# One-column matmuls that carry TensorE's bank waits in an eight-core RWKV-7 decoder layer

## The chip, the cores and the metric

The kernel runs on 8 cores of one Trainium2 chip, one prompt sequence and 16 sample tokens to a core, with no exchange between the cores. The metric is the device time of the slowest core, in microseconds.

## The reference

One decoder layer: RMSNorm, an input projection, a pooling mixer beside an RWKV-7 mixer, an output projection, and a squared-ReLU MLP.

```python
def _layer(x, S0, shift_prev, pool_buf, pos0, ...):
    h = _rmsnorm(x, norm1_g)
    proj = h @ w_in                                    # 1024 -> 2304
    pool_out, new_pool = _pool_mixer(proj[..., :POOL_W], ...)
    rwkv_out, new_S, new_shift = _rwkv7_mixer(proj[..., POOL_W:], ...)
    mix = concatenate([pool_out, rwkv_out], -1) @ w_out
    x = x + mix
    h2 = _rmsnorm(x, norm2_g)
    return x + square(relu(h2 @ w_up)) @ w_down, ...   # 1024 -> 4096 -> 1024

# inside _rwkv7_mixer, 8 heads of 64, over 2048 tokens:
def step(S, inp):
    r_t, w_t, k_t, v_t, aa_t, bb_t = inp
    sa = einsum('bhvk,bhk->bhv', S, aa_t)
    S = S * w_t[:, :, None, :] + sa[..., None] * bb_t[:, :, None, :] + v_t[..., None] * k_t[:, :, None, :]
    return S, einsum('bhvk,bhk->bhv', S, r_t)
```

## The kernel before

The 2048 tokens are worked off in tiles of 128 and steps of 256. The recurrence is done in chunks of 64 tokens: a triangular inverse by repeated squaring (`neu`, six levels for each tile), then three short dependent products for each chunk (`x`, `sa`, `m`). Each engine has a list of pieces in a fixed order, in which pieces of several tiles are interleaved, and the engines meet through semaphores. TensorE fills eight PSUM banks in turn; a fill waits for the bank to be emptied (`plan.before(key)`) and for its operands. Where a fill has both waits, the bank's is an instruction of its own (`open_in`) ahead of the first matmul, which carries the other; where it has one, the first matmul carries it (`freed` or `ready`). The MLP runs last, from about 620 us on.

Of the kernel before, what the change touches and what calls it, by code (L numbers as in the profile page):

```python
# [186 lines left out]
def build_program():  # L187
# [18 lines left out]
    with es:  # L206
        M = Mem(nc)
        PS = [es.enter_context(nc.psum_tensor(f"ps{i}", [128, 512], F32)) for i in range(8)]
# [17 lines left out]
        identb = cb("ident")  # L226
# [28 lines left out]
        hT = M.alloc("hT", [128, 8, ST + 1], BF16)  # L255
# [141 lines left out]
        DVE_H0 = steps("dve_h0", ["h0"]); DVE_NORM = steps("dve_norm", ["hT"])  # L397
# [86 lines left out]
        for slot in range(-1, NTILE + 1):  # L484
            st = (slot + 3) // 2
# [395 lines left out]
        for p in ORDER:  # L881
            kind, i = p[0], p[1]
# [221 lines left out]


        def tensor_program(pe):
            def open_in(plan, key):

                if plan.before(key) is not None:
                    pe.wait_ge(*plan.before(key))  # L1110
                return plan.bank(key)

            def freed(first, ins, plan, key):

                if first and plan.before(key) is not None:
                    ins._wait_ge(*plan.before(key))
                return ins

            def ready(first, ins, signal):

                return ins._wait_ge(*signal) if first else ins
# [3 lines left out]
            for p in ORDER:  # L1125
# [94 lines left out]
                elif kind == "ts":  # L1220
                    st, m = i // 14, i % 14
                    j = (12, 13)[m] if m < 2 else 4 * ((m - 2) % 3) + (m - 2) // 3
                    if m == 0:
                        pe.wait_ge(*DVE_NORM.at(2 * st + 1, "hT"))
                        if st == 0:
                            pe.wait_ge(*POOL_MIX.at(0, "h0"))
                        else:
                            pe.wait_ge(*DVE_H0.at(st - 1, "h0"))
                    if st == 0 and (m == 0 or m >= 2 and (m - 2) // 3 % 2 == 0):

                        pe.wait_ge(*DVE_WI.at(0 if m == 0 else 1 + (m - 2) % 3 + (m - 2) // 6 * 3, "c"))
                    pb = PS[B.bank(p)]
                    for c in range(8):
                        o = pe.matmul(pb[:, 0:ST + 1], lhsT=WIN[:, c, 512 + j * 128:512 + (j + 1) * 128], rhs=hT[:, c, :], start=(c == 0), stop=(c == 7))  # L1234
                        freed(c == 0, o, B, p)
                    o.then_inc(PE_TS.sem, 1)
                elif kind == "sig":
                    hp = i % 4
                    if i == 0:
                        pe.wait_ge(*DVE_WL.at(0, "l12b"))  # L1240
                    if hp == 0:
                        pe.wait_ge(*ACT_LORA.at(i // 4, "th")); pe.wait_ge(*DVE_LORA.at(i // 4, "zc"))
                    pb = PS[B.bank(p)]
                    for k in range(2):
                        o = pe.matmul(pb[:, k * ST:(k + 1) * ST], lhsT=L12P[:, k, hp * 128:(hp + 1) * 128], rhs=z12b[:, :], start=True, stop=True)
                        freed(k == 0, o, B, p)
                    o.then_inc(PE_SIG.sem, 1)
                elif kind == "kk":
                    if i == 0:
# [48 lines left out]
                elif kind == "neu":  # L1298
# [12 lines left out]
                    if lv < 5:  # L1311
# [7 lines left out]
                                    freed(e == 0 and hl == 0, o, B, (p, "l"))  # L1319
                        o.then_inc(PE_NL.sem, 1)  # L1320
                    if lv:
                        if lv == 5:
                            pe.wait_ge(*operands)
                        pb = PS[open_in(B, (p, "q"))]
                        for e in range(8):
                            for hl, pr in enumerate(half):
                                o = pe.matmul(pb[pr, e * CH:(e + 1) * CH], lhsT=lw[pr, e, :], rhs=QB[i % 2][pr, e, :], start=True, stop=True)  # L1327
                                ready(e == 0 and hl == 0, o, POOL_Q.at(i, "q") if lv == 1 else DVE_NQ.at(i, f"q{lv - 1}"))
                        o.then_inc(PE_NQ.sem, 1)
                elif kind == "x":  # L1330
                    ti, c, st = i // 2, i % 2, i // 4
                    cs = slice((ti % 2) * 128 + c * CH, (ti % 2) * 128 + (c + 1) * CH)
                    if c == 0:
                        pe.wait_ge(*ACT_TR.at(ti, "v1"))

                    pb = PS[B.bank(p)]
                    for hp in range(4):
                        for hl, pr in enumerate(half):
                            o = pe.matmul(pb[pr, hp * VW:(hp + 1) * VW], lhsT=ART[st % 2][pr, hp, 0, cs], rhs=Mb[i % 2][pr, hp, :], start=True, stop=False)
                            ready(hp == 0 and hl == 0, o, DVE_REC.at(i - 1, "mb") if i else POOL_MIX.at(0, "all"))  # L1340
                        for hl, pr in enumerate(half):
                            o = pe.matmul(pb[pr, hp * VW:(hp + 1) * VW], lhsT=KA[ti % 2][pr, 0, c * 4 + hp, :], rhs=VT[ti % 2][pr, c * 4 + hp, :], start=False, stop=True)
                            ready(c == 0 and hp == 0 and hl == 0, o, DVE_A.at(ti, "ka1"))
                    o.then_inc(PE_REC.sem, 1)
                elif kind == "sa":
                    ti, c = i // 2, i % 2
                    if c == 0:
                        pe.wait_ge(*DVE_NQ.at(ti, "q5"))
                    pb = PS[B.bank(p)]
                    for hp in range(4):  # L1350
                        for hl, pr in enumerate(half):
                            o = pe.matmul(pb[pr, hp * VW:(hp + 1) * VW], lhsT=QB[ti % 2][pr, c * 4 + hp, :], rhs=Xb[i % 2][pr, hp, :], start=True, stop=True)
                            ready(hp == 0 and hl == 0, o, ACT_REC.at(i, "x"))
                    o.then_inc(PE_REC.sem, 1)
                elif kind == "m":
                    ti, c, st = i // 2, i % 2, i // 4
                    cs = slice((ti % 2) * 128 + c * CH, (ti % 2) * 128 + (c + 1) * CH)
                    if c == 0:
                        pe.wait_ge(*DVE_TR.at(ti, "bk"))
                    pb = PS[B.bank(p)]  # L1360
                    for hp in range(4):
                        e = c * 4 + hp
                        for hl, pr in enumerate(half):
                            o = pe.matmul(pb[pr, hp * VW:(hp + 1) * VW], lhsT=BK[ti % 2][pr, 0, e, :], rhs=SAb[i % 2][pr, hp, :], start=True, stop=False)
                            ready(hp == 0 and hl == 0, o, ACT_REC.at(i, "sa"))
                        for pr in half:
                            o = pe.matmul(pb[pr, hp * VW:(hp + 1) * VW], lhsT=BK[ti % 2][pr, 1, e, :], rhs=VT[ti % 2][pr, e, :], start=False, stop=True)
                    o.then_inc(PE_REC.sem, 1)
# [12 lines left out]
                elif kind == "gbn":  # L1381
                    if i == 0:
                        pe.wait_ge(*DVE_WL.at(0, "rko3"))
                    if i % 2 == 0:
                        pe.wait_ge(*POOL_PRE.at(4 * (i // 2) + 3, "rkb"))
                    pb = PS[B.bank(p)]
                    for hp in range(4):
                        o = pe.matmul(pb[:, hp * 128:(hp + 1) * 128], lhsT=RKO[:, hp, :], rhs=RKB[(i // 2) % 2][:, hp, (i % 2) * 128:(i % 2 + 1) * 128], start=True, stop=True)
                        freed(hp == 0, o, B, p)
                    o.then_inc(PE_BN.sem, 1)  # L1390
                elif kind == "gvar":
                    pb = PS[open_in(B, p)]
# [1 line left out]
                elif kind == "gfin":  # L1394
                    if i == 0:
                        pe.wait_ge(*DVE_WL.at(0, "glo"))
                    if i % 2 == 0:
                        pe.wait_ge(*ACT_LORA.at(i // 2, "sgz"))
                    pb = PS[B.bank(p)]
                    for hp in range(4):  # L1400
                        o = pe.matmul(pb[:, hp * 128:(hp + 1) * 128], lhsT=GLO[:, hp * 128:(hp + 1) * 128], rhs=sgzb[(i // 2) % 3][:, (i % 2) * 128:(i % 2 + 1) * 128], start=True, stop=True)
                        freed(hp == 0, o, B, p)
                    o.then_inc(PE_GATE.sem, 1)
                elif kind == "out":
                    c0 = (i % 2) * 128
                    if i == 0:
                        pe.wait_ge(*DVE_WO.at(7, "c"))
                    if i % 2 == 0:
                        pe.wait_ge(*ACT_MIXP.at(i // 2, "m1"))
                    for dh in range(2):  # L1410
                        pb = PS[B.bank((p, dh))]
                        for c in range(8):
                            w = mixP[(i // 2) % 3][:, c, c0:c0 + 128] if c < 4 else mixT[i % 2][:, c - 4, :]
                            o = pe.matmul(pb[:, :], lhsT=w, rhs=WOUT[:, c, dh * 512:(dh + 1) * 512], start=(c == 0), stop=(c == 7))  # L1414
                            freed(c == 0, o, B, (p, dh))
                            ready(dh == 0 and c == 4, o, DVE_FIN.at(i, "g3"))
                        o.then_inc(PE_OUT.sem, 1)
                elif kind == "h2":
# [645 lines left out]
```

## Time and profile before

| | |
|---|---|
| time, median of 3 runs | 1027.19 us (1027.15 to 1028.63) |
| span of the profiled execution, slowest core | 1030.4 us |
| spans of the eight cores | 1017.9 to 1030.4 us |
| TensorE matmuls busy | 915.3 us (89%), 11747 records |
| TensorE weight loads busy | 535.6 us (52%), 11824 records |
| VectorE / ScalarE / GpSimd busy | 638.2 / 532.5 / 182.4 us |
| chain that ended last | PE 65%, DVE 12%, ACT 9%, issue 7%, DMA 6% |

PE is TensorE's matmul side, PEld its weight loads, DVE VectorE, ACT ScalarE. Matmuls are pipelined, and the duration of one is longer than the distance to the next, so distances are read from the starts. In the chain, "issue" is time in which an engine waited for nothing that the profile shows.

### The profile page before, as it was taken

How to read it: one execution, taken by the hardware profiler on the slowest of the kernel's cores; microseconds unless marked ns; L12 is line 12 of the kernel's file. 1: busy time of each engine (PE TensorE's matmuls, PEld its weight loads, DVE VectorE, ACT ScalarE, POOL GpSimd, SP SyncE). 2: the span in 40 equal slices, each digit the busy share in tenths (PEclk: the TensorE clock that was granted, in tenths of full speed). 3: DMA queues.
4: the chain of work that ended last, by engine and by line, in shares of the span. 5: the costliest groups of instructions: out<-in, count | busy, mean ns of one | idle time of the engine just before them, and what ended most of it. 6: DMA issues, size and time to landing. Idle time of an engine off the chain costs nothing.

```text
span 1030.4 us, 28721 instructions; the slowest of 8 cores (1017.9 to 1030.4 us)
## 1 busy us (share of the span) xinstructions
PE 915.3 (89%) x11747; PEld 535.6 (52%) x11824; DVE 638.2 (62%) x1306; ACT 532.5 (52%) x1094; POOL 182.4 (18%) x247
## 2 busy tenths in 40 slices
PE   2579798998987999998778899999999999999997
PEld 1346565675665766665455445444444444445443
DVE  3784988998899888988665454343324433323466
ACT  2567977787785878786455422411131122223255
POOL 0230434444435424333010000000000000000000
PEclk9779999999999999999888999999999999999999
DMA  8843222212004221032455832531132211100124
GB/s 242 235 154 126 66 76 82 94 64 85 23 24 145 74 74 44 3 98 79 151 166 183 253 115 69 182 104 42 62 123 77 87 42 41 41 21 2 62 85 183
DMA packets 38315, 99.94 MB, mean 97 GB/s; under 512 B 5372, under 2 KB 15514, under 8 KB 38170
## 3 DMA queue, kind: packets, MB, share of 16 engines
q1 hardware_dynamic: 38186, 98.11, 29.7%
q8 instruction: 94, 1.54, 0.6%
q14 instruction: 35, 0.29, 0.1%
HBM read 78.71 MB, written 19.85 MB: 96 GB/s over the span
## 4 chain that ended last, share of the span: by engine, by line
PE 65%; DVE 12%; ACT 9%; issue 7%; DMA 6%; SPq 1%; DVEq 0%; ACTq 0%
PE ps L1453 21%; PE ps L1433 20%; PE ps L1234 5%; PE ps L1414 3%; DMA stgm<-w_down 3%; PE ps L1191 3%; DMA stgw<-w_in 1%; PE ps L1393 1%; DVE WIN L1540 1%; DVE UB L1597 1%; DMA stgp<-g_lora_up 1%; PE ps L1327 1%; PE ps L1252 1%; ACT LW L1859 1%; PE ps L1315 1%
## 5 line engine op out<-in xcount | busy, mean ns | idle before, releaser
L1433 PE MATMUL ps<-H2T,WUP 128*128 128x512 bf16 x997 | 226.9, 379 | 1.6 <-issue 0.2
L1453 PE MATMUL ps<-WDN,actT 128*128 128x512 bf16 x1003 | 225.8, 379 | 2.7 <-ACT WDN L1788 1.6
L1890 ACT ACTIVATE rl<-ps 128x512 bf16<-128x512 f32 x128 | 74.3, 594 | 267.5 <-DVE actT L1657 144.5
L1453 PEld LDWEIGHTS ps<-WDN,actT 128*128 128x128 bf16 x1024 | 99.9, 98 | 121.7 <-issue 2.1
L1433 PEld LDWEIGHTS ps<-H2T,WUP 128*128 128x128 bf16 x1024 | 99.4, 98 | 117.7 <-issue 0.6
L1671 DVE SCALAR_TENSOR_TENSOR X<-ps,rs,X 128x512 f32<-128x512 f32 x128 | 93.1, 747 | 92.5 <-PE ps L1453 92.4
L1657 DVE TENSOR_TENSOR actT<-rl 128x512 bf16<-128x512 bf16 x128 | 52.7, 423 | 155.9 <-PE ps L1453 102.1
L1234 PE MATMUL ps<-hT,WIN 128*128 128x257 bf16 x896 | 123.9, 287 | 27.0 <-DVE hT L1510 8.0
L1234 PEld LDWEIGHTS ps<-hT,WIN 128*128 128x128 bf16 x896 | 86.1, 102 | 54.2 <-issue 16.4
L1820 ACT ACTIVATE TMP<-ps,pder 128x256 f32<-128x256 f32 x112 | 51.7, 472 | 50.2 <-PE ps L1234 49.7
L1602 DVE TENSOR_TENSOR QB<-ps,QB 128x512 bf16<-128x512 f32 x80 | 54.7, 683 | 14.8 <-PE ps L1327 14.7
L1788 ACT ACTIVATE WDN<-stgm 128x1024 bf16<-128x1024 f32 x32 | 33.4, 1053 | 43.0 <-DMA stgm<-w_down 43.0
L1983 POOL TENSOR_TENSOR Mf<-Mt,WC 128x260 f32<-128x260 f32 x32 | 26.7, 834 | 152.1 <-DVE Mt L1606 152.1
L1859 ACT ACTIVATE LW<-ps 128x512 bf16<-128x512 f32 x80 | 47.8, 598 | 0.9 <-PE ps L1315 0.9
L1857 ACT ACTIVATE UW<-ps 128x512 bf16<-128x512 f32 x64 | 38.3, 599 | 15.1 <-PE ps L1308 15.1
L1191 PE MATMUL ps<-WIN,hT 128*128 128x512 bf16 x113 | 29.9, 409 | 8.3 <-DVE hT L1510 5.3
L1414 PE MATMUL ps<-WOUT,mixP 128*128 128x512 bf16 x114 | 32.8, 409 | 4.8 <-issue 4.4
L1327 PE MATMUL ps<-QB,LW 64*64 64x64 bf16 x1280 | 34.6, 195 | 1.7 <-DVE QB L1602 0.9
L1414 PE MATMUL ps<-WOUT,mixT 128*128 128x512 bf16 x128 | 35.3, 401 | 0.0
L1949 POOL TENSOR_SCALAR KF<-AS,pcol,pder 128x256 f32<-128x256 f32 x32 | 22.8, 712 | 67.9 <-ACT AS L1834 67.9
L1951 POOL TENSOR_TENSOR KF<-Kb,KF 128x256 f32<-128x256 f32 x32 | 26.7, 835 | 39.2 <-DVE Kb L1535 37.7
L1960 POOL TENSOR_TENSOR KT<-KF,E 128x256 bf16<-128x256 f32 x32 | 25.3, 791 | 36.5 <-ACT E L1844 36.4
(260 smaller groups left out, 1620.9 us busy)
## 6 DMA issues: line engine op xcount, KB each, us to landing
stgm<-w_up SPq DMA_DIRECT2D x32, 512.0 KB, 3.9
stgm<-w_down SPq DMA_DIRECT2D x32, 512.0 KB, 4.2
stgw<-w_in SPq DMA_DIRECT2D x9, 1024.0 KB, 11.2
xin<-x SPq DMA_DIRECT2D x16, 512.0 KB, 4.8
xo<-x SPq DMA_DIRECT2D x16, 512.0 KB, 3.7
x<-xo SPq DMA_DIRECT2D x16, 512.0 KB, 3.0
X<-x SPq DMA_DIRECT2D x16, 512.0 KB, 5.5
y<-X SPq DMA_DIRECT2D x16, 512.0 KB, 2.7
```

Source lines behind the costliest of these rows:

```text
L1191: o = pe.matmul(pb[:, :], lhsT=hT[:, c, 1 + (i % 2) * 128:1 + (i % 2 + 1) * 128], rhs=WIN[:, c, 0:512], start=(c == 0), stop=(c == 7))
L1234: o = pe.matmul(pb[:, 0:ST + 1], lhsT=WIN[:, c, 512 + j * 128:512 + (j + 1) * 128], rhs=hT[:, c, :], start=(c == 0), stop=(c == 7))
L1327: o = pe.matmul(pb[pr, e * CH:(e + 1) * CH], lhsT=lw[pr, e, :], rhs=QB[i % 2][pr, e, :], start=True, stop=True)
L1414: o = pe.matmul(pb[:, :], lhsT=w, rhs=WOUT[:, c, dh * 512:(dh + 1) * 512], start=(c == 0), stop=(c == 7))
L1433: o = pe.matmul(pb[:, :], lhsT=WUP[fb % 2][:, c, fc * 128:(fc + 1) * 128], rhs=H2T[g][:, c, :], start=(c == 0), stop=(c == 7))
L1453: o = pe.matmul(pb[:, :], lhsT=actT[:, fc, k * 128:(k + 1) * 128], rhs=WDN[fb % 2][:, fc, dh * 512:(dh + 1) * 512], start=(fc == 0), stop= ...
L1602: dve.tensor_tensor(out=QB[i % 2][:], in0=h8(PS[B.bank((p, "q"))][:, :]), in1=QB[i % 2][:], op=ALU.add)._wait_ge(*PE_NQ.at(i, f"q{lv}")).t ...
L1657: dve.tensor_tensor(out=actT[:, fc, :], in0=rl[o % 2][:, :], in1=rl[o % 2][:, :], op=ALU.mult)._wait_ge(*ACT_UP.at(o, "rl")).then_inc(DVE_ ...
L1671: dve.scalar_tensor_tensor(out=X1[t][:, ds], in0=PS[B.bank((p, dh))][:, :], scalar=rs2[:, t:t + 1], in1=X1[t][:, ds], op0=ALU.mult, op1=AL ...
L1820: act.activation(out=TMP[i % 3][:], in_=PS[B.bank(p)][:, 1:ST + 1], func=AF.Copy, scale=OMMU(j))._wait_ge(*PE_TS.at(i, "p")).then_inc(ACT_ ...
L1859: act.activation(out=LW[(lv + 1) % 2][:], in_=h8(PS[B.bank((p, "l"))][:, :]), func=AF.Copy)._wait_ge(*PE_NL.at(i, f"l{lv}")).then_inc(ACT_ ...
L1890: act.activation(out=rl[o % 2][:, :], in_=PS[B.bank(p)][:, :], func=AF.Relu)._wait_ge(*PE_UP.at(o, "p")).then_inc(ACT_UP.sem, 1)
```

## The change

A helper `bear` issues a one-column matmul (32 rows of the identity, one weight column) into element [0, 0] of the bank, with a wait on it. `open_in` now issues it in place of a wait instruction. In the pieces that had explicit waits besides, one of the waits goes onto the fill's first matmul, and the others onto one or two such matmuls. Waits met once, on converted weights at a piece's first turn, stay as they were.

```diff
 def tensor_program(pe):
+    def bear(bank, signal):
+        pe.matmul(PS[bank][0:1, 0:1], lhsT=identb[0:32, 0:1], rhs=identb[0:32, 0:1], start=True, stop=True)._wait_ge(*signal)
+
     def open_in(plan, key):
         if plan.before(key) is not None:
-            pe.wait_ge(*plan.before(key))
+            bear(plan.bank(key), plan.before(key))
         return plan.bank(key)
...
 elif kind == "sig":
     if hp == 0:
-        pe.wait_ge(*ACT_LORA.at(i // 4, "th")); pe.wait_ge(*DVE_LORA.at(i // 4, "zc"))
+        open_in(B, p); bear(B.bank(p), ACT_LORA.at(i // 4, "th"))
...
 elif kind == "neu":
     if lv:
+        pb = PS[open_in(B, (p, "q"))]
         if lv == 5:
-            pe.wait_ge(*operands)
-        pb = PS[open_in(B, (p, "q"))]
+            bear(B.bank((p, "q")), operands)
...
 elif kind == "x":
-    if c == 0:
-        pe.wait_ge(*ACT_TR.at(ti, "v1"))
...
+            ready(c == 0 and hp == 0 and hl == 1, o, ACT_TR.at(ti, "v1"))
...
 elif kind == "sa":
     if c == 0:
-        pe.wait_ge(*DVE_NQ.at(ti, "q5"))
+        bear(B.bank(p), ACT_REC.at(i, "x"))
...
-            ready(hp == 0 and hl == 0, o, ACT_REC.at(i, "x"))
+            ready(hp == 0 and hl == 0, o, ACT_REC.at(i, "x") if c else DVE_NQ.at(ti, "q5"))
...
 elif kind == "m":
     if c == 0:
-        pe.wait_ge(*DVE_TR.at(ti, "bk"))
+        bear(B.bank(p), ACT_REC.at(i, "sa"))
...
-            ready(hp == 0 and hl == 0, o, ACT_REC.at(i, "sa"))
+            ready(hp == 0 and hl == 0, o, ACT_REC.at(i, "sa") if c else DVE_TR.at(ti, "bk"))
...
```

The pieces `ts`, `gbn`, `gfin` and `out` are changed in the same way at the first tile of each pair (`ts`: of each step after the first).

## Rows read from the trace of the kernel before

**Rows 1.** Timeline of TensorE from 300 us: start us, us, engine, line, op, out<-in, count.

```profile
301.11 0.20 PE L1379 MATMUL ps<-KA,VT 64*64 64x64 bf16 x2
301.14 0.42 PE L1308 MATMUL ps<-UW,LW 64*64 64x64 bf16 x16
301.40 0.42 PE L1315 MATMUL ps<-LW,UW 64*64 64x64 bf16 x16
301.65 0.42 PE L1327 MATMUL ps<-QB,LW 64*64 64x64 bf16 x16
```

**Rows 2.** The same timeline around a group of 16-row transposes.

```profile
447.78 0.44 PE L1327 MATMUL ps<-QB,LW 64*64 64x64 bf16 x16
448.15 0.25 PE L1177 MATMUL ps<-CB,BX 16*128 16x16 bf16 x4
448.34 0.39 PE L1245 MATMUL ps<-z12b,L12P 128*128 128x256 bf16 x2
```

**Rows 3.** Busy us of each engine in a stretch, then granted clock, DMA share, GB/s.

```profile
200.00:400.00 200.00, 179.96 (x3870) 128.97 (x3884) 178.22 (x358) 157.68 (x349) 84.83 (x105) 0.98 0.21 68
```

More of the change, by code:

```diff
@@ L1222, in tensor_program @@
                     j = (12, 13)[m] if m < 2 else 4 * ((m - 2) % 3) + (m - 2) // 3
[L1223 to L1228, printed above, removed]
+                    if m == 0 and st == 0:
+                        pe.wait_ge(*DVE_NORM.at(2 * st + 1, "hT")); pe.wait_ge(*POOL_MIX.at(0, "h0"))
                     if st == 0 and (m == 0 or m >= 2 and (m - 2) // 3 % 2 == 0):
                         pe.wait_ge(*DVE_WI.at(0 if m == 0 else 1 + (m - 2) % 3 + (m - 2) // 6 * 3, "c"))
-                    pb = PS[B.bank(p)]
+                    if m == 0 and st:
+                        pb = PS[open_in(B, p)]
+                        bear(B.bank(p), DVE_H0.at(st - 1, "h0"))
+                    else:
+                        pb = PS[B.bank(p)]
                     for c in range(8):
                         o = pe.matmul(pb[:, 0:ST + 1], lhsT=WIN[:, c, 512 + j * 128:512 + (j + 1) * 128], rhs=hT[:, c, :], start=(c == 0), stop=(c == 7))
-                        freed(c == 0, o, B, p)
+                        freed(c == 0 and not (m == 0 and st), o, B, p)
+                        ready(c == 0 and m == 0 and st > 0, o, DVE_NORM.at(2 * st + 1, "hT"))
                     o.then_inc(PE_TS.sem, 1)
@@ L1240, in tensor_program @@
                         pe.wait_ge(*DVE_WL.at(0, "l12b"))
+                    pb = PS[B.bank(p)]
                     if hp == 0:
-                        pe.wait_ge(*ACT_LORA.at(i // 4, "th")); pe.wait_ge(*DVE_LORA.at(i // 4, "zc"))
-                    pb = PS[B.bank(p)]
+                        open_in(B, p); bear(B.bank(p), ACT_LORA.at(i // 4, "th"))
                     for k in range(2):
                         o = pe.matmul(pb[:, k * ST:(k + 1) * ST], lhsT=L12P[:, k, hp * 128:(hp + 1) * 128], rhs=z12b[:, :], start=True, stop=True)
-                        freed(k == 0, o, B, p)
+                        freed(k == 0 and hp > 0, o, B, p)
+                        ready(k == 0 and hp == 0, o, DVE_LORA.at(i // 4, "zc"))
                     o.then_inc(PE_SIG.sem, 1)
@@ L1346, in tensor_program @@
                     ti, c = i // 2, i % 2
+                    pb = PS[B.bank(p)]
                     if c == 0:
-                        pe.wait_ge(*DVE_NQ.at(ti, "q5"))
-                    pb = PS[B.bank(p)]
+                        bear(B.bank(p), ACT_REC.at(i, "x"))
                     for hp in range(4):
@@ L1357, in tensor_program @@
                     cs = slice((ti % 2) * 128 + c * CH, (ti % 2) * 128 + (c + 1) * CH)
+                    pb = PS[B.bank(p)]
                     if c == 0:
-                        pe.wait_ge(*DVE_TR.at(ti, "bk"))
-                    pb = PS[B.bank(p)]
+                        bear(B.bank(p), ACT_REC.at(i, "sa"))
                     for hp in range(4):
@@ L1383, in tensor_program @@
                         pe.wait_ge(*DVE_WL.at(0, "rko3"))
+                    pb = PS[B.bank(p)]
                     if i % 2 == 0:
-                        pe.wait_ge(*POOL_PRE.at(4 * (i // 2) + 3, "rkb"))
-                    pb = PS[B.bank(p)]
+                        open_in(B, p)
                     for hp in range(4):
                         o = pe.matmul(pb[:, hp * 128:(hp + 1) * 128], lhsT=RKO[:, hp, :], rhs=RKB[(i // 2) % 2][:, hp, (i % 2) * 128:(i % 2 + 1) * 128], start=True, stop=True)
-                        freed(hp == 0, o, B, p)
+                        freed(hp == 0 and i % 2 == 1, o, B, p)
+                        ready(hp == 0 and i % 2 == 0, o, POOL_PRE.at(4 * (i // 2) + 3, "rkb"))
                     o.then_inc(PE_BN.sem, 1)
@@ L1396, in tensor_program @@
                         pe.wait_ge(*DVE_WL.at(0, "glo"))
+                    pb = PS[B.bank(p)]
                     if i % 2 == 0:
-                        pe.wait_ge(*ACT_LORA.at(i // 2, "sgz"))
-                    pb = PS[B.bank(p)]
+                        open_in(B, p)
                     for hp in range(4):
                         o = pe.matmul(pb[:, hp * 128:(hp + 1) * 128], lhsT=GLO[:, hp * 128:(hp + 1) * 128], rhs=sgzb[(i // 2) % 3][:, (i % 2) * 128:(i % 2 + 1) * 128], start=True, stop=True)
-                        freed(hp == 0, o, B, p)
+                        freed(hp == 0 and i % 2 == 1, o, B, p)
+                        ready(hp == 0 and i % 2 == 0, o, ACT_LORA.at(i // 2, "sgz"))
                     o.then_inc(PE_GATE.sem, 1)
@@ L1407, in tensor_program @@
                         pe.wait_ge(*DVE_WO.at(7, "c"))
-                    if i % 2 == 0:
-                        pe.wait_ge(*ACT_MIXP.at(i // 2, "m1"))
                     for dh in range(2):
                         pb = PS[B.bank((p, dh))]
+                        if dh == 0 and i % 2 == 0:
+                            open_in(B, (p, dh))
                         for c in range(8):
@@ L1414, in tensor_program @@
                             o = pe.matmul(pb[:, :], lhsT=w, rhs=WOUT[:, c, dh * 512:(dh + 1) * 512], start=(c == 0), stop=(c == 7))
-                            freed(c == 0, o, B, (p, dh))
+                            freed(c == 0 and (dh > 0 or i % 2 == 1), o, B, (p, dh))
+                            ready(dh == 0 and c == 0 and i % 2 == 0, o, ACT_MIXP.at(i // 2, "m1"))
                             ready(dh == 0 and c == 4, o, DVE_FIN.at(i, "g3"))
```

## The prediction

> The change acts almost wholly in the recurrent part before the MLP. TensorE nearly bounds it: between 200 and 400 us it is busy 179.96 of 200 us [rows 3], and the rest is short idle times spread over many small groups. So TensorE time added there reaches the end in part, and what is absorbed is at most those 20 us in 200.
>
> What is taken away looks free. The group at line 1308 and the one at line 1327 each stand behind a wait of their own, the one at line 1315 does not, and the three begin 0.26 and 0.25 us apart, 16 matmuls each [rows 1]. A wait already satisfied leaves no gap to win back.
>
> What is added is about 490 one-column matmuls, by my count of the fills that had an explicit wait, roughly 175 of them in the chain of lines 1308 to 1327. The nearest thing in the trace is the four small 16-row transposes at line 1177: the 64x64 group before them began at 447.78 and should have been through at 448.03, they begin at 448.15, and the next 128-row matmul begins at 448.34 [rows 2]. That is about 0.12 us to change the tile form, 0.09 for the four, and 0.10 to change back. A small matmul alone thus costs between 0.03 us (if it slips into the stream) and 0.24 us (if both changes of form are paid), less where the form changed already. At an estimated 0.07 us, 490 give 34 us of TensorE time; with about 40% taken up by idle time, 20 us remain: 1027 + 20 = 1047 us.
>
> The strongest way to the other side: the explicit waits hold TensorE's sequencer back in places that these rows do not show, some 0.05 us each, and the small matmuls slip in for 0.03 us; then 490 times 0.02 us is saved, and the time is 1017 us.
>
> I predict 1047 us, with a range of 1024 to 1078 us. Faster by over 0.2%: 0.15; within 0.2%: 0.09; slower by over 0.2%: 0.76.

## The result and the profile after

The changed kernel takes 1066.95 us (median of 4 runs) against 1027.91 us (median of 4 runs) for the kernel before: a ratio of 1.0375, 95% interval 1.0349 to 1.0400, 39 us slower. The medians in this document are taken over all runs, also over those in which one die ran at a lower clock (one of the four of the kernel before, with 1150.58 us; the median of its other three is 1027.19 us), and the ratios and intervals over the undisturbed runs alone.

| | before | after |
|---|---|---|
| time, median | 1027.91 us | 1066.95 us |
| span of the profiled execution | 1030.4 us | 1064.9 us |
| spans of the eight cores | 1017.9 to 1030.4 us | 1056.9 to 1064.9 us |
| TensorE matmuls busy | 915.3 us (77 matmul records missing) | 984.0 us (none missing) |
| chain that ended last, share of PE / issue / ACT | 65% / 7% / 9% | 79% / 3% / 3% |

The granted clock did not change: on the slowest core its mean was 0.965 before and 0.968 after, and before and after alike it lay between 0.965 and 0.978 on every core. The page after: the head, TensorE's row, the chain, and the two rows of the new small matmuls.

```profile
span 1064.9 us, 29280 instructions; the slowest of 8 cores (1056.9 to 1064.9 us)
...
PE 984.0 (92%) x12322; PEld 572.7 (54%) x12322; DVE 641.2 (60%) x1306; ACT 538.3 (51%) x1094; POOL 182.3 (17%) x247
...
PE 79%; DVE 9%; DMA 4%; issue 3%; ACT 3%; SPq 1%; DVEq 0%; ACTq 0%
...
L1108 PE MATMUL ps<-CB 32*1 32x1 bf16 x498 | 75.2, 159 | 17.7 <-DVE LW L1597 5.1
L1108 PEld LDWEIGHTS ps<-CB 32*1 32x1 bf16 x498 | 34.9, 74 | 100.5 <-issue 53.7
```

There are 498 of them. The 75.2 us busy cannot be their price, as matmuls of 159 ns overlap with their neighbours; it is read from the starts. Below is the timeline of TensorE in the stretch that answers to [rows 1]; lines 1313, 1320 and 1332 are lines 1308, 1315 and 1327 of before.

```profile
311.08 0.40 PE L1405 MATMUL ps<-sgzb,GLO 128*128 128x128 bf16 x4
311.41 0.16 PE L1108 MATMUL ps<-CB 32*1 32x1 bf16 x1
311.50 0.44 PE L1313 MATMUL ps<-UW,LW 64*64 64x64 bf16 x16
311.77 0.42 PE L1320 MATMUL ps<-LW,UW 64*64 64x64 bf16 x16
312.12 0.16 PE L1108 MATMUL ps<-CB 32*1 32x1 bf16 x1
312.21 0.44 PE L1332 MATMUL ps<-QB,LW 64*64 64x64 bf16 x16
```

Without a small matmul between them, the groups at 1313 and 1320 begin 0.27 us apart, against 0.26 us in [rows 1]. With one between them, 1320 and 1332 begin 0.44 us apart, against 0.25 us: 0.19 us for one small matmul with no idle time shown before it. It is no single case: over all 64 such pairs the median is 0.44 us. The group at 1320 should be through at about 312.02; TensorE pauses 0.10 us, issues the small matmul, and pauses 0.09 us more. The same is seen between 128-row fills: in the timeline below the group at 1391 and the one at 1397 begin 0.41 us apart, where the median of the same pair before is 0.23 us.

```profile
321.67 0.40 PE L1391 MATMUL ps<-RKB,RKO 128*128 128x128 bf16 x4
322.00 0.16 PE L1108 MATMUL ps<-CB 32*1 32x1 bf16 x1
322.08 1.12 PE L1397 MATMUL ps<-Sq,honesf 128*128 128x512 f32 x2
```

Where a fill had two waits, two small matmuls stand in a row, and they show that it is not the small matmul itself that costs: in the timeline below the fill at 1332 begins 0.11 us after the first of the two, against 0.09 us after a single one, so the second costs 0.02 us.

```profile
326.06 1.07 PE L1237 MATMUL ps<-hT,WIN 128*128 128x257 bf16 x8 [2.20 <-DVE Cb L1620]
327.06 0.18 PE L1108 MATMUL ps<-CB 32*1 32x1 bf16 x2
327.17 0.44 PE L1332 MATMUL ps<-QB,LW 64*64 64x64 bf16 x16
```

The answer to [rows 2] has a small matmul where the form of the fills changes from 64x64 to 16 rows:

```profile
471.59 0.44 PE L1332 MATMUL ps<-QB,LW 64*64 64x64 bf16 x16
471.96 0.16 PE L1108 MATMUL ps<-CB 32*1 32x1 bf16 x1
472.05 0.25 PE L1180 MATMUL ps<-CB,BX 16*128 16x16 bf16 x4
472.24 0.39 PE L1249 MATMUL ps<-z12b,L12P 128*128 128x256 bf16 x2
```

From 1332 to the transposes it is 0.46 us, against 0.37 us before: where the form changed anyway, one pause becomes two, and the price is 0.09 us. Last, the stretch that answers to [rows 3]: TensorE's matmuls are busy 11.5 us of 200 more, and VectorE, ScalarE and GpSimd less, as fewer pieces fit into the same time:

```profile
200.00:400.00 200.00, 191.44 (x3770) 133.30 (x3763) 171.25 (x342) 147.90 (x320) 76.66 (x96) 0.98 0.21 69
```

### The profile page after: what moved, and what is told of

Its sections match the earlier page's. It is cut to its first block, busy times and chain, and to the rows that moved or that the text cites. A ratio compares the mean times of both kernels' runs of the same rounds, so it can differ in the third digit from the quotient of the medians.

```text
span 1064.9 us, 29280 instructions; the slowest of 8 cores (1056.9 to 1064.9 us)
## 1 busy us (share of the span) xinstructions
PE 984.0 (92%) x12322; PEld 572.7 (54%) x12322; DVE 641.2 (60%) x1306; ACT 538.3 (51%) x1094; POOL 182.3 (17%) x247
## 4 chain that ended last, share of the span: by engine, by line
PE 79%; DVE 9%; DMA 4%; issue 3%; ACT 3%; SPq 1%; DVEq 0%; ACTq 0%
PE ps L1459 21%; PE ps L1439 20%; PE ps L1237 7%; PE ps L1419 5%; PE ps L1108 3%; PE ps L1194 3%; PE ps L1332 2%; PE ps L1313 2%; PE ps L1397 2%; PE ps L1320 2%; PE ps L1257 1%; DMA stgw<-w_in 1%; DMA stgm<-w_down 1%; DVE WIN L1546 1%; DMA stgp<-g_lora_up 1%
## 5 line engine op out<-in xcount | busy, mean ns | idle before, releaser
L1439 PE MATMUL ps<-H2T,WUP 128*128 128x512 bf16 x1024 | 231.7, 381 | 0.0
L1108 PE MATMUL ps<-CB 32*1 32x1 bf16 x498 | 75.2, 159 | 17.7 <-DVE LW L1597 5.1
L1108 PEld LDWEIGHTS ps<-CB 32*1 32x1 bf16 x498 | 34.9, 74 | 100.5 <-issue 53.7
L1194 PE MATMUL ps<-WIN,hT 128*128 128x512 bf16 x128 | 32.1, 396 | 2.1 <-DVE WIN L1546 2.1
L1419 PE MATMUL ps<-WOUT,mixT 128*128 128x512 bf16 x128 | 32.9, 379 | 1.1 <-DVE mixT L1634 1.1
```

What stands on the lines that cost most here:

```text
L1108: pe.matmul(PS[bank][0:1, 0:1], lhsT=identb[0:32, 0:1], rhs=identb[0:32, 0:1], start=True, stop=True)._wait_ge(*signal)
L1194: o = pe.matmul(pb[:, :], lhsT=hT[:, c, 1 + (i % 2) * 128:1 + (i % 2 + 1) * 128], rhs=WIN[:, c, 0:512], start=(c == 0), stop=(c == 7))
L1439: o = pe.matmul(pb[:, :], lhsT=WUP[fb % 2][:, c, fc * 128:(fc + 1) * 128], rhs=H2T[g][:, c, :], start=(c == 0), stop=(c == 7))
```

## The experiments

The theory after the two traces: TensorE pauses about 0.09 us whenever the form (rows by weight columns, the 64*64 or 32*1 of the profile's lines) changes from one matmul to the next, and a matmul of 32 rows and one weight column stands alone in its form, so it costs two such pauses between fills of one form and one more pause where the form changed anyway. The rivals: any lone short matmul costs that, as it is too short to hide the next weight load; or the wait on a matmul does; or the new places and order of the waits do. All four kernels ran on one chip, and the kernel before took 1027.51 us there.

### The small matmul in the form of its fill

```diff
 def bear(bank, signal):
-    pe.matmul(PS[bank][0:1, 0:1], lhsT=identb[0:32, 0:1], rhs=identb[0:32, 0:1], ...)._wait_ge(*signal)
+    n = 64 if ORDER[at[0]][0] in ("tr", "amat", "neu", "x", "sa", "m") else 128
+    pe.matmul(PS[bank][0:n, 0:1], lhsT=identb[0:n, 0:n], rhs=identb[0:n, 0:1], ...)._wait_ge(*signal)
```

(`ORDER[at[0]][0]` is the kind of the piece that is being issued.)

> The changed kernel, with the small matmul in the form of the fill it stands ahead of: 64 rows by 64 weight columns in the pieces of the recurrence (tr, amat, neu, x, sa, m), 128 by 128 elsewhere, still one column moved and still carrying the wait. Theory (changing the form of the array costs, about 0.09 us each way round a 32-row one-column matmul): between two fills of one form nothing is changed any more, where the form changes anyway it is changed once as before, and each small matmul costs its pitch of 0.02 to 0.03 us; 498 of them are 10 to 15 us of TensorE time, of which 5 to 9 reach the end: 1033 us (1029 to 1040), and in the trace 0.02 to 0.03 us from a small matmul to the fill behind it. Rival (any lone short matmul costs about 0.09 us on each side, since nothing is long enough to hide the next weight load behind): 1060 to 1070 us, with 0.09 us on either side as before. Rival (the wait on the matmul is what costs): 1060 to 1070 us as well.

Measured: 1032.22 us, ratio 1.0047 (1.0027 to 1.0067). The small matmuls are as many as before, 498, with the same waits, and load more weights; 34 of the 39 us are gone. The timeline of this kernel between 64x64 fills, then between 128-row fills:

```profile
334.28 0.44 PE L1315 MATMUL ps<-UW,LW 64*64 64x64 bf16 x16
334.55 0.42 PE L1322 MATMUL ps<-LW,UW 64*64 64x64 bf16 x16
334.81 0.17 PE L1109 MATMUL ps<-CB 64*64 64x1 bf16 x1
334.81 0.44 PE L1334 MATMUL ps<-QB,LW 64*64 64x64 bf16 x16
...
309.23 0.38 PE L1393 MATMUL ps<-RKB,RKO 128*128 128x128 bf16 x4
309.45 0.17 PE L1109 MATMUL ps<-CB 128*128 128x1 bf16 x1
309.48 1.10 PE L1399 MATMUL ps<-Sq,honesf 128*128 128x512 f32 x2
```

Between the 64x64 groups the small matmul begins 0.26 us after the group at 1322, with no pause; the group behind it begins in the same hundredth, and the median over the 15 pairs of that kind that have no idle time, and the small matmul between them on record, is 0.26 us, against 0.44 us with the 32-row one. Between the 128-row groups it is 0.25 us in place of 0.41 us. The 5 us that are left have a source too: TensorE is busy 929.9 us here and was 915.3 us in the kernel before, in two traces that lack nearly the same records (78 and 77), so the small matmuls still take 14.6 us, 0.03 us each, near the foretold 0.02 to 0.03 us. The experiment refutes both the short matmul and the carried wait as the cause of the pause.

### Wait instructions in place of the small matmuls

```diff
 def bear(bank, signal):
-    pe.matmul(PS[bank][0:1, 0:1], ...)._wait_ge(*signal)
+    pe.wait_ge(*signal)
```

> The changed kernel, with each small matmul replaced by a wait instruction; the waits that were moved onto first matmuls, and the order of the waits, stay as in the changed kernel. Theory (only the small matmuls cost): 1027 us, within 0.3% of the kernel before. Rival (the new order and placing of the waits costs or gains by itself): over 1032 us or under 1022 us.

Measured: 1028.42 us, ratio 0.9994 (0.9974 to 1.0014). Moving and reordering the waits changes nothing that is clear of the interval; the loss is in the small matmuls. Both kernels have their wait instructions, so this does not say what a wait instruction costs; [rows 1] do, with 0.25 us from group to group where there is one and 0.26 us where there is none. In this profile every matmul is on record, which makes it the better base for sums:

```profile
span 1025.5 us, 28782 instructions; the slowest of 8 cores (1016.1 to 1025.5 us)
...
PE 920.9 (90%) x11824; PEld 535.9 (52%) x11824; DVE 637.5 (62%) x1306; ACT 534.3 (52%) x1094; POOL 182.1 (18%) x247
```

### The wait taken off the small matmul

```diff
 def bear(bank, signal):
-    pe.matmul(PS[bank][0:1, 0:1], lhsT=identb[0:32, 0:1], ...)._wait_ge(*signal)
+    pe.wait_ge(*signal)
+    pe.matmul(PS[bank][0:1, 0:1], lhsT=identb[0:32, 0:1], ...)
```

> The changed kernel, with each wait taken off the small matmul and put on a wait instruction right ahead of it; the small matmul (32 rows, one weight column, one column moved) stays. Theory (form change): the time of the changed kernel, 1067 us (1062 to 1072), with 0.09 us on either side of each small matmul. Rival (a matmul that carries a wait holds the weight loads behind it back): most of the 39 us goes, 1028 to 1040 us.

Measured: 1069.00 us, ratio 1.0405 (1.0367 to 1.0442), the changed kernel's loss in full. So the carried wait is not the cause; and the 498 wait instructions ahead of the small matmuls add nothing to the changed kernel's 1066.95 us that is clear of the intervals. The timeline has the same distances, 0.44 us from 1321 to 1333:

```profile
308.14 0.42 PE L1321 MATMUL ps<-LW,UW 64*64 64x64 bf16 x16
308.49 0.16 PE L1109 MATMUL ps<-CB 32*1 32x1 bf16 x1
308.58 0.31 PE L1333 MATMUL ps<-QB,LW 64*64 64x64 bf16 x7
```

### The rows of the fill, but one weight column

```diff
 def bear(bank, signal):
-    pe.matmul(PS[bank][0:n, 0:1], lhsT=identb[0:n, 0:n], rhs=identb[0:n, 0:1], ...)._wait_ge(*signal)
+    pe.matmul(PS[bank][0:1, 0:1], lhsT=identb[0:n, 0:1], rhs=identb[0:n, 0:1], ...)._wait_ge(*signal)
```

(against the first experiment)

> The first experiment with one weight column in place of 64 or 128: the small matmul has as many rows as the fill behind it and a single weight column. It tells whether rows alone make the form. If rows and columns both count (64 by 32 is another form than 64 by 64): about 1067 us, with 0.09 us on either side. If only rows count: the first experiment's time, by the form theory 1029 to 1040 us. By the rival that any lone short matmul costs: 1060 to 1070 us, as in the first experiment.

Measured: 1066.80 us, ratio 1.0383 (1.0352 to 1.0415). The right number of rows alone saves nothing, so the number of weight columns belongs to the form. The first three lines show the usual pair, with one weight column ahead of 64x64 fills; the last four have one weight column ahead of fills of 128 rows by 16 columns:

```profile
310.03 0.42 PE L1322 MATMUL ps<-LW,UW 64*64 64x64 bf16 x16
310.38 0.16 PE L1109 MATMUL ps<-CB 64*1 64x1 bf16 x1
310.47 0.31 PE L1334 MATMUL ps<-QB,LW 64*64 64x64 bf16 x8
...
516.39 0.16 PE L1109 MATMUL ps<-CB 128*1 128x1 bf16 x1
516.42 3.31 PE L1189 MATMUL ps<-WOUT,mixTs 128*16 128x512 bf16 x8
519.56 0.17 PE L1109 MATMUL ps<-CB 128*1 128x1 bf16 x1
519.59 1.89 PE L1189 MATMUL ps<-WOUT,mixTs 128*16 128x512 bf16 x8
```

The same instruction that costs 0.09 us ahead of 64 or 128 weight columns is 0.03 us from a fill of 16 columns: one and 16 columns share a form. So it is not the single column that hurts, but the change. The rows belong to the form as well: in the changed kernel the small matmul in this very place has 32 rows and one weight column, and there it pays, 0.09 us to the fill.

```profile
516.39 0.16 PE L1108 MATMUL ps<-CB 32*1 32x1 bf16 x1
516.48 3.02 PE L1187 MATMUL ps<-WOUT,mixTs 128*16 128x512 bf16 x8
```

## Why the direction was right and the size too small

The main cause of the outcome: each of the 498 added matmuls has 32 rows and one weight column, a form (rows by weight columns) that none of the fills beside it has, and TensorE pauses about 0.09 us each time the form changes from one matmul to the next. With the same 498 matmuls and waits in the form of the fill behind them (64 by 64 or 128 by 128) the kernel took 1032.2 us; in the 32-row form it took 1067.0 us, and the kernel before 1027.5 to 1027.9 us. With the right number of rows and one weight column it took 1066.8 us. The Trainium skill, "TensorEngine Tiling (Array Packing)", section Key Properties, says that changing the tiling mode, and not just the tile, drains TensorE; by that rule a small matmul in the form of its neighbours causes no drain, and the runs agree: 0.09 us a change, and 1032.2 us for the matched form.

Point by point:

- *The change acts almost wholly in the recurrent part, before the MLP.* Right. In the profiled run 449 of the 498 small matmuls stand before the first matmul of the MLP. The last matmul of the recurrence begins at 583.8 us, against 549.7 us with wait instructions in the same places: 34 of the 39 us are lost by then. (The two parts overlap: before the change the first matmul of the MLP came at 536 us already, and not at about 620 us.)
- *TensorE nearly bounds the stage, and only part of its added time reaches the end.* Right. Against the kernel with wait instructions in the same places (TensorE busy 920.9 us, span 1025.5 us) the changed kernel has 63.1 us more TensorE time and a span 39.4 us longer: 38% went into time in which TensorE had been idle (104.6 us, now 80.9 us). The prediction took 40%, but had no row for that share, only the bound of 20 us of idle time in 200; that it fits so well is in part luck. What shrank is mostly waiting for other engines: TensorE's idle time that VectorE ends went from 53.0 to 41.9 us and that which ScalarE ends from 24.9 to 17.1 us, as their results are ready when the later TensorE comes. The chain that ended last is 79% TensorE, after 65% in the kernel before.
- *A satisfied wait instruction costs nothing.* Right, as far as the runs resolve it. In the kernel before, a group of 64x64 matmuls with a wait instruction ahead of it begins 0.25 us after the group ahead of it, and one without 0.27 us (medians over 60 and 47 pairs without idle time). With the waits of the changed kernel put on 498 wait instructions, one ahead of each small matmul, it took 1069.0 us in place of 1067.0 us, inside the intervals, though the pause there could hide a small cost. So the change had nothing to win. With wait instructions put back for the small matmuls, and the waits still in their new places, the kernel took 1028.4 us, the time of before within the interval of the ratio (0.9974 to 1.0014), so the new places and order did not matter either.
- *About 490 small matmuls, of 0.03 to 0.24 us, 0.07 us each.* The count was right (498); the price of 0.07 us is the step that failed. The sum took 34 us of TensorE time; it was 63.1 us, 0.127 us each. The price of a change was at hand: 0.12 and 0.10 us, read off four 16-row transposes in the trace before; it measured 0.09 to 0.10 us. What was missed is how many pay it, and how many pay it twice. Of the places where small matmuls stand, 144 lie between two 64x64 fills and 120 between two 128-row fills, and each of those pays both changes, 0.18 to 0.19 us (from 0.25 to 0.44 us in the first kind, from 0.23 to 0.42 us in the second); 172 lie where the form changes between 64 and 128 anyway, and pay 0.09 us more, or 0.11 us with two small matmuls in a row. The first two kinds alone are 264 times 0.185, or 49 us; the third is some 16 us; less comes of those where TensorE waited in any case. The 0.07 us was a middle between "slips into the stream" and "pays both", and the first of these never happened: no 32-row matmul lay less than 0.08 us ahead of its fill.
- *With 0.127 us in place of 0.07 us the rest of the sum holds*: the forecast's own 490 times 0.127 us times its 60% is 37 us, and 1027 + 37 is 1064 us, near the 1067 us measured. With 0.07 us it gave a loss of 20 us and a time of 1047 us, where 39 us were lost.
- *The way to a faster kernel, in which wait instructions hold TensorE's sequencer back.* It did not happen: with the wait on an instruction of its own ahead of the same small matmul the kernel took 1069.0 us, and with the wait on the small matmul 1067.0 us; the intervals of the two ratios (1.0367 to 1.0442 and 1.0349 to 1.0400) overlap, so neither wait is shown to be the cheaper one. And the 32-row matmuls did not slip in for 0.03 us; they took 0.127 us each.

## What to carry to other kernels

A tiny matmul is cheap only in the form of its neighbours: it takes both the rows and the weight columns of the 64x64 or 128x128 fills beside it. Before adding a matmul as a carrier of a wait, look at whether the group behind a wait instruction begins later than the one behind none; here it did not, and even the carriers in the matched form cost 5 us (ratio 1.0047, interval 1.0027 to 1.0067). To price an added piece, count how often it stands between two groups of one form and how often the form changes there anyway, and take the price of one change from a timeline of the kernel before.

## What the runs showed of the hardware

- A change of form costs 0.09 to 0.10 us each way, at a granted clock of 0.97 on average, also when a single column is all that stands between two changes. The medians of the distance from the 32-row small matmul to its fill were 0.09 us for 64x64 and 128-row fills alike.
- Loading the larger weights is cheaper than a change: the matched small matmuls take 0.10 us for each weight load (94 to 153 ns) against 0.07 us (74 ns) for the single column, and yet they cost 14.6 us of TensorE time in all (929.9 us against 915.3 us in the kernel before, both traces with nearly the same 78 and 77 records missing), 0.03 us each, in place of 0.127 us.
- Ahead of a fill of 128 rows and 16 weight columns, a small matmul of 128 rows and one weight column is 0.03 us from the fill, and one of 32 rows and one weight column 0.09 us. So rows count; and one weight column behaves as 16 do, and not as 64 or 128 (0.09 to 0.10 us). Where the boundary lies was not tried.
- A wait instruction that was already satisfied left no gap: 0.25 us from one 64x64 group to the next with it, 0.27 us without, as medians in the kernel before.
- What TensorE does in the pause was not seen: the records give starts, and the ends are modelled. That TensorE drains then is what the Trainium skill, "TensorEngine Tiling (Array Packing)", section Key Properties, says; the runs show the length of the pause and what brings it on.
